# A two-layer hybrid decoder step on one core: the per-layer embeddings' product computed in the projection stage instead of the mix stage

## The chip, the cores and the metric

The kernel runs on one core of one Trainium2 chip. The metric is the device time of one execution in microseconds (us). Engines are named as in the profile: PE (TensorE) multiplies matrices, DVE, ACT and POOL work on vectors, SP issues transfers; "SPq", "ACTq" and so on are the engines' own instruction queues. All data are fp32.

## What is computed

Two layers, each over 1,024 prompt rows and 8 sample rows of width 1,024. The part of a layer that matters here:

```
z   = x @ W_in                                  # combined projection, 8 prompt tiles + 1 sample tile
...                                             # attention, mLSTM, short convolution give y
h1  = LayerNorm(alpha * x + y @ W_out)
moe = HierMoE(h1)                               # 32 experts, top 2 of one group
ple = (p @ W_pe) * sigmoid(h1 @ W_pg)           # per-layer embeddings, p: rows x 256, W_pe: 256 x 1024
x'  = LayerNorm(alpha * h1 + moe + ple)
```

p and W_pe are inputs of the layer, so p @ W_pe can be computed before h1 is known. The sum alpha * h1 + ple is called BASE.

## The kernel before

The rows are cut into 9 tiles: 8 prompt tiles of 128 rows (TP = 8) and the sample tile (LAST = 8, 8 rows). Each layer is a chain of phases, and each phase ends with a barrier of all engines. PE's order within a phase is written out by hand, and every engine works through its own program in order, with semaphores between them.

**Projection** (`stream_project_prepare`, from L238). A loop over t normalises and transposes the rows of tile t, multiplies them with W_in in five column chunks (`projected`, L524), and works between the chunks on tile u = t - 1: latents, queries, keys, values of the attention (L553 to L607), and a chunk of the mLSTM recurrence. Layer 0 begins by loading a tile of x, the gains and the first chunk of W_in on SP. Layer 1 also gathers the experts' rows of each token (POOL, L495) and adds them on DVE (L725); PE runs four `kept_busy` matmuls of the identity (L235) before its first transposes (`rows_turned(0)`, L509). At the end of the loop (tile 7's attention inputs, the sample tile's latents, the final state at L614) there are further `kept_busy` matmuls, 1, 1 and 5. SP then stores queries, loads the first head pair for the attention (L221 to L230), stores the last chunk's Y (L454) and the sample's Z (L457), and waits for all stores (L458 to L466).

**Mix** (`mix_route_experts`, from L1922). y @ W_out, the first layer norm, the router's logits, and a first gate. W_pe is loaded at L2090 by SP, the tiles of p at L2501 by ACT. The *early* tiles (0, 1, 2, 3, the sample tile, 4) then each go through: gate matmuls on PE (L2280, 32 records a tile, sigmoid on ACT); two transposes of p (`p_turned`, L2247) and ACT's copy of them; the product with W_pe (`embeddings`, L2296, 4 matmuls in 8 records a tile; L2190 for the sample tile); on DVE the product times the sigmoid (L2844) and the sum with alpha * h1 (L2847); ACT's store of BASE (L2542). Beside this DVE computes the routing table, POOL scatters every token's row to the experts' buffer XR (L2171, 18 scatters), and SP loads the first experts' weights and then, once XR has landed, the first experts' rows (L2094).

PE goes on with `rows_turned` (L2257) as soon as these rows are there. The *deferred* tiles (5, 6, 7) are done in six halves among the experts' quads (four blocks of 32 rows): a half's gate (`deferred_gate`, L2306, 16 records), the quad's first product (`gate_up`, L2390, 64 records), the previous quad's second product (`down`, L2410, 32 records), and the half's product with W_pe (`deferred_embedding`, L2315, 4 records). There are 5 buffers for experts' weights. Three are free at the beginning; the others lie over the gate's weights and the embeddings' buffers and are filled only after the last half (SP waits at L2142). The order of SP's loads comes from a planned list of due times (L2120 on).

Of the kernel before, what the change touches and what calls it, by code (L numbers as in the profile page):

```python
# [12 lines left out]
P = 128  # L13
# [191 lines left out]
ZB = 2  # L205

# [31 lines left out]
def stream_project_prepare(nc, d, layer, ident, cache, first):  # L238
# [5 lines left out]
    with Phase(nc) as ph:  # L244
# [12 lines left out]
        if entry:  # L257
            zero = ph.sb("pj_zero", [P, D])
            zero_stored = d["sw"]["zero_stored"]
        else:  # L260
            r1 = ph.sb("pj_r1", [P, D])
            r2 = ph.sb("pj_r2", [P, D])

# [55 lines left out]

        zp = [ph.ps(f"pj_zp{i}", [P, 512]) for i in range(ZB)]  # L320
        f = [ph.ps(f"pj_f{i}", [P, 512]) for i in range(6)]

        loaded, z_stored, y_kept = ph.sem2("loaded"), ph.sem2("z_stored"), ph.sem2("y_kept")
        rows_in = d["sw"]["rows_in"]
# [31 lines left out]
        with nc.Block() as block:  # L356
            @block.sync
            def _(sp):
# [13 lines left out]

                def first_pair_loaded():
# [3 lines left out]
                    first.load_qk(sp, d, 0)  # L377
                    sp.wait_ge(turned, 2 * NT)
# [11 lines left out]
                if entry:  # L390
                    sp.dma_start(ident[:, :], d["c_ident"]).then_inc(d["sw"]["ident_loaded"], 16)
                load(0)
                if not entry:
                    sp.wait_ge(rows_in, 32 * NT * (layer - 1) + 32)
# [23 lines left out]
                for t in range(NT):  # L418
                    u = t - 1
                    if t + 3 < NT:  # L420
                        load(t + 3)
                    if is_chunk(u):
                        latents_stored(u, P)
# [28 lines left out]
                    if is_chunk(u):  # L452
                        sp.wait_ge(y_ready, u + 1)
                        sp.dma_start(d["Y"][rows(u), CONVW + H * VD:], y[:, :]).then_inc(y_stored, 16)  # L454
                    if t == LAST:
                        sp.wait_ge(z_ready, NZ * LAST + SBANKS)
                        sp.dma_start(d["Z"][PAD + SEQ:PAD + SEQ + DECB], z[0:DECB, LAST % 2, :]).then_inc(z_stored[LAST % 2], 16)  # L457
# [6 lines left out]
                for s in range(2):  # L464
                    sp.wait_ge(y_kept[s], 16 * len(range(s, NT, 2)))
                    sp.wait_ge(z_stored[s], 16 * len(range(s, NT, 2)))  # L466

            @block.gpsimd
            def _(pool):
# [16 lines left out]
                for t in range(NT):  # L486
# [7 lines left out]
                    for k, r in ((0, r1), (1, r2)):  # L494
                        pool.indirect_dma_start(r[0:n, :], None, d["YR"], bass.IndirectOffsetOnAxis(ap=row[0:n, k, t:t + 1], axis=0),  # L495
                                                bounds_check=XROWS - P - 1, oob_is_err=True).then_inc(rows_in, 16)

            @block.tensor
            def _(pe):
# [110 lines left out]
                def state_turned():  # L610
                    pe.wait_ge(st_out, TP)
                    pe.wait_ge(z_ready, NZ * LAST + SBANKS)
                    for h in range(NH):
                        last = pe.transpose(zp[0][0:VX, h * P:(h + 1) * P], state[:, h // 2, (h % 2) * VX:(h % 2 + 1) * VX], ident[:, :])  # L614
# [30 lines left out]

                def part(t, pos):
# [5 lines left out]
                if not entry:  # L652
                    pe.wait_ge(added, 1)
                    kept_busy(pe, f[0][:, :], ident, 4)
                else:
                    pe.wait_ge(d["sw"]["ident_loaded"], 16)
                rows_turned(0)
                for t in range(NT + 1):
                    u = t - 1
                    part(t, 0)  # L660
                    if t == 1:
                        pe.wait_ge(mp_loaded, 80)
                        pe.wait_ge(ml_loaded, 48)
                        pe.wait_ge(started, 13)
                    if is_chunk(u):
                        queries_keys_turned(u)
                    part(t, 1)
                    if is_tile(u):
                        latents_turned(u)
                    part(t, 2)  # L670
# [13 lines left out]
                    if is_chunk(u):  # L684
                        values(u)
                        if t == LAST:
                            pe.wait_ge(q_out, 2 * u + 2)
                            kept_busy(pe, f[4][:, :], ident, 1)
# [8 lines left out]
                    if u == LAST:  # L697
# [2525 lines left out]
```

## Time and profile before

| | us |
|---|---|
| median of 3 runs | 2395.8 (2395.1 to 2400.8) |
| the profiled execution | 2399.43 |
| its span in the trace | 2396.9 |
| mean granted clock of PE, share of full speed | 0.988 |

Two to three us of an execution lie outside its span. A matmul of 128x128 by 128x512 in fp32 appears as two records; a group's mean duration of a record is longer than the distance from one record to the next, since matmuls overlap. In the timeline several records of a line stand in one row, with their count behind "x"; in brackets is PE's idle time before the row and what ended it. "L12" is a line of the kernel.

### The profile page before, as it was taken

The page shows a single profiled execution, that of the slowest core. Times are in us where ns is not written, and L with a number is a line of the kernel's source. Part 1 is how long each engine was busy: PE and PEld are TensorE (multiplying, and loading weights), DVE is VectorE, ACT ScalarE, POOL GpSimd, SP SyncE. Part 2 cuts the span into 40 slices and gives each one's busy share as a digit, 9 for nine tenths or more (in the row PEclk, how much of TensorE's full clock was granted, in tenths as well). Part 3 has the DMA queues.
Part 4 walks back from the last instruction along what each step waited for, and adds up shares of the span by engine and source line. Part 5 has one row for each costly group of instructions (what it writes and reads, how often), then busy time and mean ns, then how long its engine had stood idle before and what let it go on. Part 6 is the DMA issues. An engine that isn't in the chain of part 4 may idle for free. (4 is left out here: it accounts for less than half of the span.)

```text
span 2396.9 us, 39431 instructions
## 1 busy us (share of the span) xinstructions
PE 2238.1 (93%) x14524; PEld 1161.0 (48%) x14524; DVE 1162.3 (48%) x2954; ACT 729.7 (30%) x1454; POOL 336.6 (14%) x514
## 2 busy tenths in 40 slices
PE   7999997989999999999699999788999999999986
PEld 3555554657455443333255555455655544333333
DVE  3454545765786322222445554566668762222226
ACT  2555554543211111000145554544423011110012
POOL 1021006830000300000100000197000020000012
PEclk9999999999999999999899999999999999999998
DMA  9467117643520969999752422575424147899976
GB/s 353 162 247 263 60 55 200 165 118 121 197 58 5 359 243 376 416 420 416 276 190 94 126 68 62 143 201 135 149 75 151 31 170 294 331 400 421 420 320 251
DMA packets 229640, 511.85 MB, mean 214 GB/s; under 512 B 60614, under 2 KB 138382, under 8 KB 204088
## 3 DMA queue, kind: packets, MB, share of 16 engines
q1 hardware_dynamic: 181192, 385.63, 44.6%
q0 software_dynamic: 27136, 85.62, 10.1%
q10 hardware_dynamic: 21120, 38.07, 4.3%
q8 instruction: 117, 1.92, 0.3%
q14 instruction: 75, 0.61, 0.1%
HBM read 382.90 MB, written 126.32 MB: 212 GB/s over the span
## 5 line engine op out<-in xcount | busy, mean ns | idle before, releaser
L524 PE MATMUL pj_zp<-pj_w,pj_xT 128*128 128x512 f32 (+1 forms) x1280 | 503.8, 541 | 8.7 <-DMA pj_w<-in_w_in 8.6
L524 PEld LDWEIGHTS pj_zp<-pj_w,pj_xT 128*128 128x128 f32 x1280 | 225.4, 192 | 206.5 <-issue 191.4
L2390 PE MATMUL op_bank<-ex_wgu,h 128*32 128x512 f32 x2688 | 298.5, 600 | 11.0 <-DMA ex_wgu<-in_e_up 10.1
L2208 PE MATMUL op_bank<-op_wout,op_hT 128*128 128x512 f32 x512 | 224.9, 597 | 1.5 <-DVE op_hT L2691 1.5
L2390 PEld LDWEIGHTS op_bank<-ex_wgu,h 128*32 128x32 f32 x2688 | 86.6, 111 | 207.5 <-issue 204.5
L2952 DVE TENSOR_TENSOR ex_h<-ex_sil,op_bank 128x256 f32<-128x256 f32 x42 | 17.7, 422 | 348.5 <-ACT ex_sil L2589 348.5
L2208 PEld LDWEIGHTS op_bank<-op_wout,op_hT 128*128 128x128 f32 x512 | 96.7, 192 | 117.2 <-issue 115.1
L2410 PE MATMUL op_bank<-ex_wd,ex_hT 128*32 128x512 f32 x1344 | 149.5, 593 | 2.6 <-DVE ex_hT L2961 1.4
L1283 ACT ACTIVATE at_p<-at_s,at_nmx 128x640 f32<-128x640 f32 (+7 forms) x128 | 94.8, 740 | 160.1 <-DVE at_nmx L1246 159.7
L2589 ACT ACTIVATE ex_sil<-op_bank 128x256 f32<-128x256 f32 x42 | 16.1, 383 | 414.9 <-PE op_bank L2390 414.9
L2280 PE MATMUL op_bank<-op_wpg,op_hT 128*128 128x512 f32 x256 | 112.7, 593 | 0.0
L1193 PE MATMUL at_tp<-ident,at_p 128*128 128x128 f32 x576 | 88.4, 281 | 25.5 <-DVE at_pT L1252 22.4
L2171 POOL DMA_INDIRECT scratch_XR<-h,route_row x36 | 36.6, 1018 | 510.5 <-DVEq L2916 500.1
L1244 DVE TENSOR_REDUCE at_mx<-at_s 128x1 f32<-128x640 f32 (+7 forms) x128 | 97.0, 758 | 4.4
L982 ACT ACTIVATE pj_z<-pj_zp 128x512 f32<-128x512 f32 (+1 forms) x80 | 43.2, 540 | 178.0 <-PE pj_zp L524 178.0
L2410 PEld LDWEIGHTS op_bank<-ex_wd,ex_hT 128*32 128x32 f32 x1344 | 44.6, 110 | 101.9 <-issue 95.9
L495 POOL DMA_INDIRECT pj_r<-scratch_YR,route_row x18 | 18.9, 1051 | 533.0 <-DMA scratch_YR<-op_hT 346.4
L1193 PEld LDWEIGHTS at_tp<-ident,at_p 128*128 128x128 f32 x576 | 62.8, 141 | 54.7 <-issue 49.7
L1183 PE MATMUL at_s<-first_qk 96*128 96x512 f32 (+3 forms) x192 | 76.9, 516 | 8.9 <-PEq L116 8.9
L2306 PE MATMUL op_bank<-op_wpg,op_hT 128*128 128x512 f32 x192 | 84.4, 593 | 0.0
L1242 DVE TENSOR_TENSOR at_s<-at_s,at_mask 128x128 f32<-128x128 f32 x128 | 38.1, 297 | 90.3 <-PE at_s L1183 89.3
L2280 PEld LDWEIGHTS op_bank<-op_wpg,op_hT 128*128 128x128 f32 x256 | 48.2, 191 | 57.4 <-issue 57.2
(496 smaller groups left out, 3451.8 us busy)
## 6 DMA issues: line engine op xcount, KB each, us to landing
ex_wgu<-in_e_gate SPq DMA_DIRECT2D x64, 1024.0 KB, 13.2
ex_wgu<-in_e_up SPq DMA_DIRECT2D x64, 1024.0 KB, 15.3
ex_wd<-in_e_down SPq DMA_DIRECT2D x64, 1024.0 KB, 18.1
h<-scratch_XR SPq DMA_DIRECT2D x42, 512.0 KB, 17.2
scratch_XR<-pj_zero POOLq DMA_DIRECT2D x38, 512.0 KB, 7.8
pj_w<-in_w_in SPq DMA_DIRECT2D x8, 2048.0 KB, 19.0
pc_ckv<-in_cache_ckv SPq DMA_DIRECT2D x200, 64.0 KB, 1.9
cv_cch<-scratch_Z POOLq DMA_DIRECT2D x48, 256.0 KB, 4.3
```

Source lines behind the costliest of these rows:

```text
L524: last = pe.matmul(zp[c % ZB][:, 0:cn], xT[:, t % 2, k, :], w[:, k, c0:c0 + cn], start=(k == 0), stop=(k == KC - 1), skip_group_check=True)
L982: act.activation(z[:, t % 2, c0:c0 + cn], zp[c % ZB][:, 0:cn], ACT.Copy).then_inc(z_ready, 1)
L1183: last = pe.matmul(scores_of(n)[:, c:min(c + 512, width)], queries(j, s)[:, qb * P:(qb + 1) * P], keys(j, s)[:, c:min(c + 512, width)], st ...
L1193: last = pe.transpose(tp[e][:, kb % 4, :], probs[small(n)][units[n][1]][:, kb, :], ident[:, :])
L1242: st.did(dve.tensor_tensor(diag, diag, mask[:, :], ALU.add))
L1244: st.did(dve.tensor_reduce(mx[:, k:k + 1], out[:, 0:(qb + 1) * P], AX.X, ALU.max))
L1283: act.activation(probs[small(n)][s][:, 0:qb + 1, :].rearrange("p b n -> p (b n)"), scores_of(n)[:, 0:(qb + 1) * P], ACT.Exp, bias=nmx[:, k ...
L2208: last = pe.matmul(op[n][:, :], hT[:, t, c, :], wout[:, c, n * 512:(n + 1) * 512], start=(c == 0), stop=(c == KC - 1))
L2280: last = pe.matmul(gpair[i % 2][n][:, :], hT[:, t, c, :], wpg[:, c, n * 512:(n + 1) * 512], start=(c == 0), stop=(c == KC - 1))
L2306: last = pe.matmul(dbank[:, :], hT[:, DEFERRED[j], c, :], wpg[:, c, n * 512:(n + 1) * 512], start=(c == 0), stop=(c == KC - 1))
L2390: last = pe.matmul(gu[q % 2][part], xT[q % 2][:, c, part], wgu[s][:, :, c, :], start=(c == 0), stop=(c == KC - 1), skip_group_check=True)
L2410: last = pe.matmul(yp[n][part, :], heT[:, q % 2, c, part], wd[s][:, c, n * 512:(n + 1) * 512], start=(c == 0), stop=(c == 1), skip_group_c ...
```

## The change

W_pe is loaded and p @ W_pe computed in the projection, tile by tile, and kept in a scratch tensor PLE (PLES for the sample tile) in the chip's memory; the mix loads it from there.

- **Head of the projection**, both layers: SP loads all of W_pe and the first three tiles of p right behind the first tile of x, ahead of the gains and W_in. PE does six transposes and 12 matmuls (`head_products`) before `rows_turned(0)`; layer 1's four `kept_busy` matmuls go. ACT copies the results out, in layer 1 half of them ahead of the first layer norm's steps, and stores three tiles of PLE. In layer 1 SP waits for the first of the two gathers only.
- **Tail**: five tiles of p and W_pe are loaded during t = 6 and t = 8. Fourteen pieces, `fill(0)` to `fill(13)`, stand among the last instructions of PE's loop and in place of its `kept_busy` matmuls: 12 transposes, 20 matmuls, one sample product. ACT copies each out and stores five tiles of PLE and PLES; SP's final waits count these stores.
- **SP's last stores**: the sample's Z is stored behind the last V store, the last Y between the two loads of the first head pair.
- **Mix**: the loads of W_pe and p, the transposes, copies and products with W_pe go. ACT loads tiles of PLE into the place of W_pe, two ahead, the later ones behind a store of BASE. DVE multiplies the sigmoid with that buffer. PE waits no more for DVE between tiles, and `gates(1, 1)` is cut in two around the routing's two small matmuls.

```diff
+PLE_HEAD = 3
+PLE_TAIL = TP - PLE_HEAD
+PLE_TURNS = -(-(PLE_TAIL + 1) // 2)
+PLE_FILLS = PLE_TURNS + 2 * PLE_TAIL + 1
...
+                def values_of_chunk_stored(u):
+                    sp.wait_ge(y_ready, u + 1)
+                    sp.dma_start(d["Y"][rows(u), CONVW + H * VD:], y[:, :]).then_inc(y_stored, 16)
...
                     first.load_qk(sp, d, 0)
+                    values_of_chunk_stored(TP - 1)
...
                 load(0)
+                load_head()
                 if not entry:
-                    sp.wait_ge(rows_in, 32 * NT * (layer - 1) + 32)
+                    sp.wait_ge(rows_in[0], 16 * NT * (layer - 1) + 16)
...
+                    if t == LAST:
+                        sp.wait_ge(z_done, NZ * LAST)
+                        load_tail_w(1)
...
+                    if t == 0:
+                        sp.wait_ge(ple_stored, 16 * PLE_HEAD)
...
+                        sp.wait_ge(z_ready, NZ * LAST + SBANKS)
+                        sp.dma_start(d["Z"][PAD + SEQ:PAD + SEQ + DECB], z[0:DECB, LAST % 2, :]).then_inc(z_stored[LAST % 2], 16)
...
+                    if t + 2 == LAST:
+                        load_tail_p()
+                        load_tail_w(0)
...
+                def head_products():
+                    pe.wait_ge(head_in, 32)
+                    for j in range(PLE_HEAD):
+                        for c in range(2):
+                            last = pe.transpose(f[j // 2][:, (2 * (j % 2) + c) * P:(2 * (j % 2) + c + 1) * P], p_head[:, j, c::2], ident[:, :])
+                        if j % 2 == 1 or j == PLE_HEAD - 1:
+                            last.then_inc(head_turned, 1)
+                    for k in range(2 * PLE_HEAD):
+                        j, n = divmod(k, 2)
+                        if k % 4 == 0:
+                            pe.wait_ge(head_pT, j // 2 + 1)
+                        for c in range(2):
+                            last = pe.matmul(head_banks[k][:, :], pT_head[:, j, c, :], wpe_head[:, c, n * 512:(n + 1) * 512], start=(c == 0), stop=(c == 1))
+                        last.then_inc(head_done, 1)
...
+                def fill(k):
+                    bank = zp[k % 2]
+                    if k < 2:
+                        pe.wait_ge(z_ready, NZ * LAST + 1 + k)
+                    else:
+                        pe.wait_ge(fill_out, k - 1)
+                    if k < PLE_TURNS:
+                        if k == 0:
+                            pe.wait_ge(tail_p_in, 16 * len(p_parts))
+                        for i in range(2 * k, min(2 * k + 2, PLE_TAIL + 1)):
+                            for c in range(2):
+                                at = 2 * (i % 2) + c
+                                last = pe.transpose(bank[:, at * P:(at + 1) * P], p_tail(i)[:, c::2], ident[:, :])
+                    elif k < PLE_FILLS - 1:
+                        j, n = divmod(k - PLE_TURNS, 2)
+                        if j == n == 0:
+                            pe.wait_ge(tail_w_in, 32)
+                        for c in range(2):
+                            last = pe.matmul(bank[:, :], pT_tail[:, j, c, :], wpe_tail[c][:, n * 512:(n + 1) * 512], start=(c == 0), stop=(c == 1))
+                    else:
+                        for c in range(2):
+                            for part, cols in sample_parts():
+                                last = pe.matmul(bank[part, 0:SCOLS], pT_tail[:, PLE_TAIL, c, 0:SROWS], wpe_tail[c][:, cols],
+                                                 start=(c == 0), stop=(c == 1), skip_group_check=True)
+                    last.then_inc(fill_done, 1)
...
-                    pe.wait_ge(added, 1)
-                    kept_busy(pe, f[0][:, :], ident, 4)
-                else:
+                if entry:
                     pe.wait_ge(d["sw"]["ident_loaded"], 16)
+                head_products()
                 rows_turned(0)
+                pe.wait_ge(head_out, 2)
...
-                            kept_busy(pe, f[4][:, :], ident, 1)
+                            fill(0)
+                            fill(1)
...
+                        fill(7)
                         state_turned()
+                        fill(8)
                     if t == LAST:
-                        kept_busy(pe, f[4][:, :], ident, 1)
+                        fill(2)
+                        fill(3)
                     if is_tile(u):
                         queries_turned(u)
+                    if t == LAST:
+                        fill(4)
                     if u == LAST:
-                        kept_busy(pe, zp[1][:, :], ident, 5)
+                        for k in range(9, PLE_FILLS):
+                            fill(k)
...
+                def load_embedding(i):
+                    t = (EARLY + DEFERRED)[i]
+                    buf, src = (emb[:, i % 2, :], d["PLE"][rows(t)]) if t < TP else (emb[:, i % 2, 0:SCOLS], d["PLES"])
+                    act.dma_start(buf, src).then_inc(emb_in[i % 2], 16)
...
-                        sp.wait_ge(late_emb, HALVES)
+                        sp.wait_ge(late_mul, HALVES)
...
-                pe.wait_ge(l_ready, NT)
-                p_turned(0)
-                p_turned(1)
-                embeddings(0)
                 gates(1, 0)
+                gates(1, 1, range(0, KC // 2))
+                pe.wait_ge(r_loaded, CONSTS)
                 pe.wait_ge(r_ready, 1)
-                pe.wait_ge(pT_ready, 2)
                 pe.matmul(bank[6][:, 0:NT * NE], ones[:, :], OS[:, :, :].rearrange("p t e -> p (t e)"), start=True, stop=True)
                 pe.matmul(bank[7][:, 0:NT * NE], before[:, :], OS[:, :, :].rearrange("p t e -> p (t e)"), start=True, stop=True).then_inc(r_pe, 1)
-                gates(1, 1)
-                embeddings(1)
+                gates(1, 1, range(KC // 2, KC))
...
-                    if quads[0] < HALVES:
-                        deferred_embedding(quads[0])
-                    else:
+                    if quads[0] >= HALVES:
...
+                    if i + 2 < NT:
+                        load_embedding(i + 2)
...
-                        st.did(TT(half, op[n][:, :], half, ALU.mult))
+                        st.did(TT(half, emb[:, i % 2, n * 512:(n + 1) * 512], half, ALU.mult))
```

## Rows read from the trace of the kernel before

**Rows 1.** The page, part 1: busy time, share of the span, instructions.
```profile
PE 2238.1 (93%) x14524; PEld 1161.0 (48%) x14524; DVE 1162.3 (48%) x2954; ACT 729.7 (30%) x1454; POOL 336.6 (14%) x514
```

**Rows 2.** Groups by line and shape on PE: busy, mean ns, idle before them and its releasers.
```profile
L2296 PE MATMUL op_bank<-op_wpe,op_pT 128*128 128x512 f32 x80 | 36.0, 593 | 0.0
...
L2315 PE MATMUL op_bank<-op_wpe,ms_C 128*128 128x512 f32 x48 | 23.8, 619 | 0.0
...
L2247 PE MATMUL op_bank<-ident,op_p 128*128 128x128 f32 x36 | 7.9, 302 | 5.7 <-DVEq L2929 2.9 <-ACT op_pT L2531 2.2 <-DVE op_L L2735 0.6
...
L2190 PE MATMUL op_bank<-op_wpe,op_pT 128*32 128x256 f32 x32 | 2.1, 385 | 0.0
```

**Rows 3.** PE's timeline, layer 0, mix: start, duration, instruction, idle before it.
```profile
839.39 0.39 PE L2247 MATMUL op_bank<-ident,op_p 128*128 128x128 f32 x2
839.61 3.60 PE L2296 MATMUL op_bank<-op_wpe,op_pT 128*128 128x512 f32 x8
843.05 1.05 PE L2257 MATMUL op_bank<-ident,h 128*128 128x128 f32 x8
```

**Rows 4.** What SP's queue waited for, 780 to 860 us: total, times, longest.
```profile
SPq L2094 <- DMA scratch_XR<-h,route_row: 35.6, 1, 35.6
```

**Rows 5.** One line's instructions: row loads L2094 (820 to 846), base stores L2542 (795 to 840).
```profile
L2094 SPq DMA_DIRECT2D h<-scratch_XR x4: 342/388/432, 827.8 to 844.1; - x4
...
DMA to landing us min/median/max: 3.6/4.0/5.6
...
L2542 ACTq DMA_DIRECT2D scratch_BASE<-op_sig x4: 332/776/1296, 799.1 to 839.8; - x4
...
DMA to landing us min/median/max: 3.2/6.9/9.8
```

**Rows 6.** Windows: stretch, its length, busy time by engine, granted clock, DMA share, GB/s.
```profile
4.00:16.00 12.00, 1.94 (x8) 1.57 (x8) 4.42 (x8) 2.64 (x4) 0.00 (x0) 1.00 1.00 344
800.00:815.00 15.00, 15.00 (x37) 6.72 (x36) 2.51 (x3) 0.93 (x2) 10.50 (x11) 1.00 1.02 410
815.00:828.00 13.00, 13.00 (x105) 6.50 (x103) 2.96 (x5) 2.13 (x5) 0.00 (x0) 1.00 1.02 407
860.00:1085.00 225.00, 218.12 (x1670) 83.30 (x1668) 57.91 (x100) 20.88 (x30) 0.00 (x0) 1.00 0.95 387
1000.00:1085.00 85.00, 82.54 (x748) 30.77 (x740) 26.07 (x47) 2.68 (x7) 0.00 (x0) 1.00 1.01 420
```

**Rows 7.** PE's waits in the deferred and expert stretch of layer 0, 860 to 1112 us.
```profile
PE op_bank L2390 <- DMA ex_wgu<-in_e_up: 5.4, 2, 2.7
```

**Rows 8.** PE's timeline at the head of the projection, layer 0, then layer 1.
```profile
11.72 1.94 PE L509 MATMUL pj_f<-ident,first_qk 128*128 128x128 f32 x8 [11.72 <-DVE first_qk L748]
16.08 4.63 PE L524 MATMUL pj_zp<-pj_w,pj_xT 128*128 128x512 f32 x5 [2.41 <-DMA pj_w<-in_w_in]
...
1168.20 5.20 PE L235 MATMUL pj_f<-ident 128*128 128x512 f32 x8 [12.60 <-DVE first_qk L725]
...
1181.21 15.82 PE L524 MATMUL pj_zp<-pj_w,pj_xT 128*128 128x512 f32 x32 [4.36 <-DMA pj_w<-in_w_in]
1198.90 3.27 PE L524 MATMUL pj_zp<-pj_w,pj_xT 128*128 128x512 f32 x7 [1.87 <-DMA pj_w<-in_w_in]
```

**Rows 9.** PE's timeline at the tail of the projection, layer 0, then layer 1.
```profile
347.27 1.02 PE L235 MATMUL pj_f<-ident 128*128 128x512 f32 x2
349.00 0.30 PE L590 MATMUL pj_f<-ident,ml_rows 100*128 100x100 f32 x1 [0.71 <-ACT ml_rows L1057]
...
362.71 1.08 PE L607 MATMUL pj_f<-ident,mp_q 128*96 128x128 f32 x8 [1.60 <-DVE mp_q L856]
363.63 4.46 PE L235 MATMUL pj_zp<-ident 128*128 128x512 f32 x10
371.70 0.67 PE L1183 MATMUL at_s<-first_qk 96*128 96x512 f32 x1 [3.61 <-PEq L116]
...
1540.33 2.04 PE L1183 MATMUL at_s<-first_qk 96*128 96x512 f32 x2 [5.25 <-PEq L116]
```

More of the change, by code:

```diff
@@ L451, in _ @@
                         first_pair_loaded()
[L452 to L457, printed above, removed]
+                    if 0 <= u < TP - 1:
+                        values_of_chunk_stored(u)
                 sp.wait_ge(c_stored, 32 * NT)
@@ L667, in _ @@
                     part(t, 1)
+                    if u == LAST:
+                        fill(5)
                     if is_tile(u):
                         latents_turned(u)
+                    if u == LAST:
+                        fill(6)
                     part(t, 2)
@@ L1083, in _ @@
                 act.dma_start(d["QT"][:, :, rows(LAST, DECB)].rearrange("h p n -> p h n"), qT[:, :, 0:DECB]).then_inc(q_last, 16)
+                for k in range(9, PLE_FILLS):
+                    filled_out(k)
 PAIRS = H // 2
@@ L2087, in _ @@
                     if t == 2:
-                        for buf, src in ((wpe[:, :, :].rearrange("p k n -> p (k n)"), of_layer(d["w_pe"], layer).rearrange("(p k) n -> p (k n)", k=2)),
-                                         (idx[:, :], d["c_idx"]), (valid[:, :], d["c_valid"]), (before[:, :], d["c_before"]), (part[:, :], d["c_part"])):
+                        for buf, src in ((idx[:, :], d["c_idx"]), (valid[:, :], d["c_valid"]), (before[:, :], d["c_before"]), (part[:, :], d["c_part"])):
                             sp.dma_start(buf, src).then_inc(r_loaded, 16)
@@ L2240, in logits_turned @@
                     pe.matmul(lb[:, 0:NR], lT[:, :], fold[:, :], start=True, stop=True).then_inc(lb_done, 1)
-                def p_turned(k):
-                    pe.wait_ge(p_loaded[k % 2], 16 * (k // 2 + 1))
-                    if k:
-                        pe.wait_ge(pT_ready, k)
-                    for c in range(2):
-                        last = pe.transpose(ptp[:, c, :], pp[:, k % 2, c::2], ident[:, :])
-                    last.then_inc(pt_done, 1)
                 def rows_turned(q):
@@ L2270, in first_gate, with gates @@
                         last.then_inc(g_done, 1)
-                def gates(i, n):
+                def gates(i, n, chunks=range(KC)):
                     t = EARLY[i]
@@ L2307, in deferred_gate @@
                     last.then_inc(late_gate, 1)
-                def deferred_embedding(h):
-                    j, n = divmod(h, 2)
-                    pe.wait_ge(late_sig, h + 1)
-                    if h == 0:
-                        pe.wait_ge(pT_ready, NT)
-                    for c in range(2):
-                        last = pe.matmul(dbank[:, :], pTd[:, j, c, :], wpe[:, c, n * 512:(n + 1) * 512], start=(c == 0), stop=(c == 1))
-                    last.then_inc(late_emb, 1)
                 pe.wait_ge(step.loaded, 192)
@@ L2507, in _ @@
                     if t == SAMPLE_PARTS + 1:
-                        act.wait_ge(s_ready, 1)
-                        for k in range(2):
-                            load_p(k)
+                        for i in range(2):
+                            load_embedding(i)
                     if t + 2 < NT:
@@ L3126, in decoder_trunk @@
                         ("Y", (ROWS, D)), ("QT", (H, QK, ROWS)), ("KT", (H, QK, ROWS)), ("V", (ROWS, H * VD)),
[L3127 removed]
+                        ("BASE", (ROWS, D)), ("PLE", (ROWS, D)), ("PLES", (P, SCOLS)), ("DECAY", (NH, P))):
         d[name] = nc.dram_tensor(f"scratch_{name}", shape, F32, kind="Internal").ap()
```

177 lines of the change are left out of this document (101 added, 76 removed).

## The prediction

> **What bounds the kernel now.** The first view is the page's share of the span: PE is busy 93% of it [rows 1], which invites the reading that whatever leaves PE leaves the time. Three further views test this. The groups by shape say what there is to take away in the two mix stages together: 36.0 us of products with W_pe at L2296, 23.8 at L2315, 7.9 of transposes with 5.7 of idle time before them, 2.1 for the sample tiles [rows 2]. PE's timeline shows where the early part ends: the last transposes at 839.39, the last product at 839.61, and the experts' first rows at 843.05 with no idle time before them [rows 3], so there PE is late, not the data. How early the data are is in the queue's waits: SP stands 35.6 us for the scatter into XR [rows 4] and issues the row loads at 827.8; they land 3.6 to 5.6 us later [rows 5], at 831.4 at the earliest. PE's lead over the data is thus only 843.05 - 831.4 = 11.6 us, against some 23 that the change takes out. The windows say why the scatter ends so late: the transfers' share is 1.02, 407 to 410 GB/s, throughout 800 to 828; later it is 0.95 over 860 to 1085 and 1.01 from 1000 on at 420 GB/s [rows 6]. So the mix is bound by PE with transfers close behind, while head and tail of the projection are bound by chains in which PE takes part [rows 8, 9].
>
> **The Trainium skill** ("Perfetto Trace Analysis", Identifying the Most-Contended Engine) says that matmul busy time is no good measure of how near PE is to its limit, and prefers the weight loads' share; that is 48% here [rows 1]. Were PE the only limit, as the 93% suggests, all of its removed work would count, 2 x (23.1 + 11.9) us, and the time would be about 2353 us; by that page the figure promises no such thing, and the waits and windows agree with it [rows 4 to 6].
>
> **The change part by part, per layer.**
>
> *Mix, early part.* PE loses five tiles of 3.44 us (from 839.61 to 843.05 [rows 3]), 17.2; half of the sample's 2.1, 1.0; nine tiles' transposes at 0.22 (839.39 to 839.61 [rows 3]), 2.0; and half the 5.7 of idle time [rows 2], 2.9. That is 23.1, and PE stands before the rows at 819.9. The table, DVE's work on which doesn't depend on these products except through the first tile's gate, and the start of the scatter I cost at no change. But the loads of PLE tiles and earlier BASE stores now run while the scatter does; the loads of W_pe and p that go came before it. A tile is 0.52 MB; five of them before the scatter ends are 2.6 MB, at 410 GB/s [rows 6] 6.4 us. The bounds are no delay (free share) and 11.6 us of it (the whole lead gone). BASE stores that share the queues land in 3.2 us at best and 9.8 at worst [rows 5], so traffic is felt, and I take 6.4: scatter done at 834.2, rows at 837.8, gain 5.3. PE then idles 18 us. After 12.60 us of idle time eight filler records took 5.20 us, and after the initial idle eight transposes 1.94 against 1.05 warm [rows 3, 8]; a record pair of L2296 is 0.86, so the filler should take 3.44. The restart costs 1.8 on the one and 0.9 on the other, and I take 2.3. **Net -3.0** a layer, bounds +2.3 (no gain) and -9.3 (all of the lead).
>
> The Trainium skill ("DMA: Bandwidth & Descriptors", Where 436 GB/s comes from) puts the memory's limit for one core at about 358 GB/s; 2.6 MB would then cost 7.3 us instead of 6.4 and the gain would be 4.4. The 410 and 420 GB/s of these windows lie above that figure, so the row decides.
>
> *Mix, deferred and expert part.* Six halves of L2315, 23.8 / 12 = 2.0 us each with their start, of which the first also covers the wait for the hidden rows: 10.6 saved if PE alone counts. The transfers' idle share over 860 to 1085 is 5%, 11 us [rows 6], and no faster PE can save more than its part of that; PE already waits 5.4 us here for weights [rows 7]. I give back half, 5.5, and charge three more PLE tiles less the ones hidden, 1.3: **-4.2** a layer. Bounds -1 and -10.6. DVE's multiplication from the buffer instead of PSUM, and the ACT loads' issue, I cost at nothing, as DVE and ACT have idle time around them; if not, SP's wait at L2142 for the last half is what is late next.
>
> *Head, layer 0.* 1.44 MB (W_pe and three tiles of p) go ahead of W_in. At 344 GB/s over 4 to 16 us [rows 6] the first chunk lands 4.2 us later than at 16.08 [rows 8], at 20.3. PE's products take 12 x 0.86 = 10.3, the six transposes 0.7, ACT's copy between them and the cold start some 2.8: 13.8. The inputs (2.0 MB with the tile of x, 5.7 us at that rate, after some 4 for the issues and the landing) are there at about 9.8, so the products end at 23.6, and `rows_turned(0)` with its copy, some 2, brings `projected(0)` to 25.6. Before, it began at 16.08 but cold: 4.63 us for five records that are worth 2.15 [rows 8], so in effect at 18.6. **+7.0**, bounds +4.5 (inputs and clock better by 2.5) and +9. PE's wait for the first two copies holds only `projected(0)`, which has just waited longer for W_in. SP's new wait for three PLE stores at t = 0 holds the loads of cache pages and the stores of that step, all far ahead of their readers; without that cover the whole of it would be some 3 us, once a layer.
>
> *Head, layer 1.* The products take the place of fillers that took 5.20 from 1168.20 [rows 8]; PE waited 4.36 for W_in at 1181.21 and 1.87 at 1198.90. The products end near 1179.5, ACT's copies push the first layer norm to the same time, and W_in's first chunk lands 3.5 us later by the 1.44 MB at 410 GB/s, less some 2 by SP's shorter wait; later chunks, for which PE waits as well, keep part of it: **+3.0**, bounds 0 and +6.
>
> *Tail.* From 347.27 [rows 9] PE has 20.8 us up to the end of the last filler (363.63 + 4.46), of which fillers are 6.3 and five idles 5.05 (0.71 the first, 1.60 the last). There stay 9.5, and the fills add 20 x 0.86 + 1.0 + 6 x 0.22 = 19.5. With 0.5 not covered PE ends at 376.8. Then come ACT's copy, the store's landing and the barrier: 4.4, between the 3.61 that follow the last filler today and 6. Attention starts at 381.2 against 371.70: **+9.5** in layer 0, bounds +7 and +12. In layer 1 it starts at 1540.33, 1.6 later in its phase, so **+7.9**, bounds +5 and +10.5. Each fill waits for ACT's copy of the one before the last, and ACT's queue carries its own chain between them; I count that within the 0.5. The reordered stores of Y and Z shorten a wait that is now shorter than the fills; I cost them at nothing. SP's move past its queue of small loads costs nothing either: what it issues earlier is 1.3 MB of W_pe and p at t = 6, behind a store and with a full tile of PE work before its first reader.
>
> **The sum.** 7.0 + 3.0 + 9.5 + 7.9 = +27.4; 2 x (3.0 + 4.2) = -14.4; +13.0 against the profiled execution's 2399.4, so 2412.4. That execution is 3.6 above the median, hence 2408.8 for the median.
>
> **The rivals.**
>
> *PE sets the pace of the whole mix (faster).* The scatter keeps its end at 827.8 because its queue gets its share whatever ACT loads, and weights arrive in time. Then the early part gains 11.6 less 2.3 and the experts 10.6, 2 x 19.9 = 39.8; with +27.4 that is 12.4 less, 2383. It decides at the first row load: issued at 828 and not later than 830, and no more weight waits than before. The idle 5% and the free lead speak for it; the 1.02 against. Chance 0.20.
>
> *The scatter is not delayed, the experts stay bound by their weights (no change).* 2 x (9.3 + 4.2) = 27.0 against 27.4: 2396. Chance 0.14.
>
> *The head is hidden (no change).* PE was waiting for W_in in both layers [rows 8]; if W_in's chunks come no later and the products fill that wait, +10.0 falls away: 2399. The share of transfers there leaves little. Chance 0.08.
>
> *Transfers take all (slower still).* The delay eats the lead, restart included, and the experts gain nothing: +27.4, 2423. Chance 0.12.
>
> That the change does not do what it says I give no chance: the work is moved explicitly.
>
> **How the numbers follow.** About 0.3%, 7.2 us, can be told from no change. The forecast has 0.46. Slower is 0.46 + 0.12, same 0.14 + 0.08, faster 0.20. The extremes of the bounds are 2373 (+16.5 and -39.8) and 2436 (+37.5 and +2.6), but all would have to fall on one side; from the first rival's 2383 to the last one's 2423, a little beyond at both ends, 2381 to 2425, holds 8 in 10. The sum's own range is 2400 to 2418.
>
> **What would show it.** Right: PE idle for 10 to 20 us before the experts' first rows, row loads issued near 834, PE's clock lower there; attention's first matmul in layer 0 near 388 on the new clock of the run (7 from the head, 9.5 from the tail); the expert stage shorter by under 6 us. Wrong: row loads still at 828 after allowing for the head's and tail's shift; an expert stage shorter by 9 or more; a tail that ends as now; `projected(0)` of layer 0 before 20 us.

## The result and the profile after

The changed kernel takes 2427.3 us (2426.9 to 2429.4) where the kernel before took 2397.4 in the same comparison: a ratio of 1.0125, 95% interval 1.0108 to 1.0143, some 30 us. The forecast was 2408.8, in a range of 2381 to 2425. The profiled execution took 2427.72, its span 2426.0, 29.1 more than before.

PE's line on the page hardly changes: its busy time is 3.1 us less [rows 1], as the work has moved and not gone, and took the place of fillers besides.

```profile
PE 2235.0 (92%) x14488; PEld 1158.9 (48%) x14488; DVE 1161.7 (48%) x2954; ACT 747.6 (31%) x1481; POOL 336.1 (14%) x514
```

Where the 29.1 us are is read from the start of the same instruction in both timelines. First PE's timeline at the head of the projection, layer 0 and then layer 1:

```profile
9.11 1.52 PE L702 MATMUL pj_f<-ident,pc_kr 128*128 128x128 f32 x6 [9.11 <-DMA pc_kr<-in_p_all]
...
24.95 24.27 PE L577 MATMUL pj_zp<-pj_w,pj_xT 128*128 128x512 f32 x56 [1.37 <-ACT pj_xT L1076]
...
1184.01 1.56 PE L702 MATMUL pj_f<-ident,pc_kr 128*128 128x128 f32 x6 [12.80 <-DMA pc_kr<-in_p_all]
...
1198.48 1.16 PE L562 MATMUL pj_f<-ident,first_qk 128*128 128x128 f32 x8 [1.23 <-DVE first_qk L851]
1200.46 14.35 PE L577 MATMUL pj_zp<-pj_w,pj_xT 128*128 128x512 f32 x32 [0.82 <-ACT pj_xT L1076]
1218.00 4.54 PE L577 MATMUL pj_zp<-pj_w,pj_xT 128*128 128x512 f32 x6 [3.19 <-DMA pj_w<-in_w_in]
```

L702 is the turning of p, L577 the product with W_in. It begins at 24.95 (at 16.08 before, but with a cold clock [rows 8]); by the last values of the phase (L638, at 352.87 against 346.41) the head has cost 6.5 us. In layer 1 the products wait 12.80 for p and W_in's chunks still come late (3.19). Then the starts of attention, again in both layers:

```profile
386.86 5.72 PE L1337 MATMUL at_s<-first_qk 96*128 96x512 f32 x8 [4.05 <-PEq L116]
...
1568.80 4.18 PE L1337 MATMUL at_s<-first_qk 96*128 96x512 f32 x6 [4.96 <-PEq L116]
```

They stood at 371.70 and 1540.33 [rows 9]. And the mix of layer 0, from W_out's last full tile to the second row tile of the experts:

```profile
735.77 15.67 PE L2355 MATMUL op_bank<-op_wout,op_hT 128*128 128x512 f32 x32 [2.13 <-DVE h L2793]
...
825.41 14.00 PE L2419 MATMUL op_bank<-op_wpg,op_hT 128*128 128x512 f32 x32
859.24 1.97 PE L2396 MATMUL op_bank<-ident,h 128*128 128x128 f32 x8 [19.83 <-DMA h<-scratch_XR]
861.00 8.19 PE L2431 MATMUL op_bank<-op_wpg,op_hT 128*128 128x512 f32 x16
869.02 1.06 PE L2396 MATMUL op_bank<-ident,h 128*128 128x128 f32 x8
```

PE finishes its early tiles at about 839.4 and stands for 19.83 us; the first rows come at 859.24, which is 16.19 later than before [rows 3], when attention was 15.16 later. Counted from the start of attention PE is through 18.8 us sooner than before, and its rows come 1.0 later. POOL's first scatter, before and after, shows that the scatter begins 19.9 us later, 4.7 more than attention's shift:

```profile
790.11 1.09 POOL L2171 DMA_INDIRECT scratch_XR<-h,route_row  x1 [250.66 <-DVEq L2916]
```

```profile
809.97 1.09 POOL L2318 DMA_INDIRECT scratch_XR<-h,route_row  x1 [254.42 <-DVEq L2999]
```

What PE waits for is seen in SP's waits between 770 and 880 us, and in the landing of the row loads (L2241), and of ACT's loads of the product (L2603) between 790 and 850:

```profile
SPq L2241 <- DMA scratch_XR<-h,route_row: 43.4, 1, 43.4
```

```profile
L2241 SPq DMA_DIRECT2D h<-scratch_XR x4: 343/383/422, 855.6 to 861.2; - x4
...
DMA to landing us min/median/max: 3.6/5.8/10.7
```

```profile
L2603 ACTq DMA_DIRECT2D op_emb<-scratch_PLE x5: 450/1001/1582, 794.8 to 843.7; - x5
...
DMA to landing us min/median/max: 4.7/9.4/14.0
```

SP's wait for the scatter is 43.4 us instead of 35.6 [rows 4], and the loads of half a megabyte that are new here take 9.4 us in the median. The windows around it (length, busy times by engine, granted clock, share of the transfers, GB/s):

```profile
809.00:824.00 15.00, 15.00 (x71) 6.69 (x73) 6.90 (x17) 0.31 (x1) 10.98 (x11) 1.00 1.01 397
824.00:840.00 16.00, 15.41 (x60) 6.65 (x52) 6.08 (x9) 2.31 (x5) 7.01 (x8) 1.00 1.02 416
840.00:856.00 16.00, 0.00 (x0) 0.00 (x0) 2.52 (x3) 0.04 (x1) 0.00 (x0) 0.59 0.90 364
1000.00:1100.00 100.00, 97.82 (x892) 35.40 (x884) 28.18 (x50) 3.45 (x9) 0.00 (x0) 1.00 1.01 413
```

At 1.01 and 1.02 the transfers are as full as before [rows 6]. The granted clock (1.00 is its level of 2.4 GHz, 0.50 that of 1.2 GHz) is 1.00 in these windows but for the one in which PE does nothing, where its mean is 0.59. PE's waits from there to the end of the layer:

```profile
PE op_bank L2396 <- DMA h<-scratch_XR: 19.8, 1, 19.8
PE op_bank L2493 <- DMA ex_wgu<-in_e_up: 5.7, 3, 4.1
PE op_bank L2513 <- DMA ex_wd<-in_e_down: 5.4, 3, 2.3
```

Waits for experts' weights are 11.1 us where they were 6.5 (5.4 of it in [rows 7], 1.1 for the second weights): 4.6 of the 11.9 us that PE no longer works there are spent standing.

Put together, with each step measured as a difference of starts (layer 1's phase begins 15.4 us later, its first load at 1174.09 against 1158.71):

| step | forecast | layer 0 | layer 1 |
|---|---|---|---|
| head of the projection | +7.0, +3.0 | +6.5 | +5.1 |
| tail | +9.5, +7.9 | +8.7 | +8.0 |
| attention to the experts' first rows | -5.3 | +1.0 | -0.3 |
| first rows to the end of the layer | -4.2, and +2.3 for the clock | -0.8 | +2.7 |

The four steps of both layers come to 30.9; the last stage gives 1.8 back.

### The profile page after: what moved, and what is told of

It reads as the page before. It is cut to its first block and busy times, and to the rows that moved or that the text cites. A ratio compares the mean times of both kernels' runs of the same rounds, so it can differ in the third digit from the quotient of the medians.

```text
span 2426.0 us, 39398 instructions
## 1 busy us (share of the span) xinstructions
PE 2235.0 (92%) x14488; PEld 1158.9 (48%) x14488; DVE 1161.7 (48%) x2954; ACT 747.6 (31%) x1481; POOL 336.1 (14%) x514
## 5 line engine op out<-in xcount | busy, mean ns | idle before, releaser
L577 PE MATMUL pj_zp<-pj_w,pj_xT 128*128 128x512 f32 (+1 forms) x1280 | 501.2, 538 | 5.5 <-DMA pj_w<-in_w_in 3.2
L577 PEld LDWEIGHTS pj_zp<-pj_w,pj_xT 128*128 128x128 f32 x1280 | 224.0, 191 | 201.9 <-issue 193.0
L2493 PE MATMUL op_bank<-ex_wgu,h 128*32 128x512 f32 x2688 | 300.1, 601 | 12.6 <-DMA ex_wgu<-in_e_up 11.5
L2396 PE MATMUL op_bank<-ident,h 128*128 128x128 f32 x336 | 48.6, 290 | 46.0 <-DMA h<-scratch_XR 39.4
```

The lines of the kernel that those rows point to most:

```text
L577: last = pe.matmul(zp[c % ZB][:, 0:cn], xT[:, t % 2, k, :], w[:, k, c0:c0 + cn], start=(k == 0), stop=(k == KC - 1), skip_group_check=True)
L2396: last = pe.transpose(tpe[c // 4][:, c % 4, :], xe[q % XSLOTS][:, c::KC], ident[:, :])
L2493: last = pe.matmul(gu[q % 2][part], xT[q % 2][:, c, part], wgu[s][:, :, c, :], start=(c == 0), stop=(c == KC - 1), skip_group_check=True)
```

## The experiments

Each ratio is to the kernel before on the same chip, whose median there was 2400 to 2402 us; the expectations count from 2397, so a time may look 4 us too long, and the ratio then counts for more. Theory A is the account above: the projection pays all of the time, and the mix gives nothing back since transfers take what PE gives. The first two kernels take the change apart.

**The projection alone**: the changed file with the mix of before, which computes the product once more.

> The changed kernel's projection (head, tail, stores of the product, reordered stores) with the mix of before, which computes the product once more and reads nothing of the scratch tensor. Theory A (the mix gains nothing, the projection costs all): attention's first matmul 15.2 us later in layer 0 and 28.1 in layer 1 in sum, the time about 2397 + 28 = 2425 us, within 4 of the changed kernel. Rival B (the projection costs less than that and the mix of the change loses the rest to transfers): below 2415.

Measured: 2425.8 us, ratio 1.0102 (1.0076 to 1.0128). That is 24 us of the 30; rival B's 2415, a ratio of 1.0074 to 2397.4, lies just outside. Attention starts 14.9 us later in layer 0 and 23.6 in layer 1, where theory A had 15.2 and 28.1. Most of the missing 4.5 is the expert stage of layer 0, which took 3.3 us less here than in the trace of the kernel before, with the same code.

**The mix alone**: the file of before with the changed mix; as nothing computes the product ahead of it, the mix loads rows of y_all in its place.

```diff
-buf, src = (emb[:, i % 2, :], d["PLE"][rows(t)]) if t < TP else (emb[:, i % 2, 0:SCOLS], d["PLES"])
+buf, src = (emb[:, i % 2, :], d["y_all"][rows(t)]) if t < TP else (emb[:, i % 2, 0:SCOLS], d["y_all"][0:P, 0:SCOLS])
```

> The mix of the change with the projection of before; the loads of the product's tiles have the same size and time but come from another tensor of rows, so the values of the per-layer embeddings are not the reference's (and layer 1's routing differs). Theory A (transfers take all that PE gives back): experts' first rows in layer 0 at 843 to 845, its end within 1 us of before, time 2397 +- 4. Rival B (PE set the pace of the mix, the loss lies in the projection alone or in its after-effects): rows 8 to 11 us earlier, 2375 or less.

Measured: ratio 1.0001 (0.9989 to 1.0012). SP's first row load and PE's first row tile in layer 0:

```profile
836.78 1.29 SPq L2088 DMA_DIRECT2D h<-scratch_XR  x3
```

```profile
840.51 1.97 PE L2243 MATMUL op_bank<-ident,h 128*128 128x128 f32 x8 [20.22 <-DMA h<-scratch_XR]
```

The row load stood at 827.8 [rows 5]. PE, ahead of time without the products, stands 20.22 us. Its rows come 2.5 us earlier than before: theory A had them no earlier, rival B 8 to 11 earlier, and the 2.5 are gone again by the end. Some 32 us of PE's work per layer are gone (17.2 + 1.0 + 2.0 + 11.9) and the time is the same: this is theory A's half of the matter, shown without the projection. The two halves together are 1.0103; the 0.0022 that are missing to 1.0125 lie within the intervals.

**What delays the scatter**: the changed kernel without the seven later loads in each mix.

```diff
-                    if i + 2 < NT:
-                        load_embedding(i + 2)
```

> The changed kernel without the seven later loads of the product's tiles in each mix; the buffers of the first two tiles are used again for all, so these embeddings' values are not the reference's. Theory A (these loads hold up the scatter by 7.9 us, and the experts' weights follow the rows): scatter 37 to 39 us long from its first instruction to the first row load instead of 45.6, experts' first rows some 7 us earlier in each layer, and the experts' weights 3.7 us earlier by the missing 1.6 MB; 2427 - 14 to -20 = 2407 to 2413. Rival B (the weights' stream decides whenever the rows come): rows earlier, but the end of each mix unmoved, 2420 to 2427. Rival C (the scatter was slow for another reason, such as earlier base stores): scatter still above 43 us.

Measured: 2413.9 us, ratio 1.0046 (1.0033 to 1.0059); that is 13 us below the changed kernel by the times, and 19 by the two ratios. In layer 0:

```profile
849.43 1.30 SPq L2241 DMA_DIRECT2D h<-scratch_XR  x3
```

```profile
853.04 1.97 PE L2396 MATMUL op_bank<-ident,h 128*128 128x128 f32 x8 [14.22 <-DMA h<-scratch_XR]
```

From POOL's first scatter (809.37) to this row load are 40.1 us; in the changed kernel they are 45.6 (809.97 to 855.59), in the one before 37.7 (790.11 to 827.85). So 5.5 of the 7.9 us are the loads. The other 2.4 are left when they are gone; base stores, which a faster PE brings into this time, were not taken away by themselves, so that they are the cause is only argued. Rivals B and C both fall: the end follows the rows, and the scatter is faster. The stage behind the rows is shorter too, by 3.0 us in layer 0 and 2.1 in layer 1.

**A later start that the prediction did not have**: the changed kernel with the first two loads issued elsewhere.

```diff
+                        for i in range(2):
+                            sp.dma_start(emb[:, i, :], d["PLE"][rows(EARLY[i])]).then_inc(emb_in[i], 16)
...
-                    if t == SAMPLE_PARTS + 1:
-                        for i in range(2):
-                            load_embedding(i)
```

> The changed kernel with the first two loads of the product's tiles issued by SP at t = 2 of the mix instead of by ACT beside the sample's stores at t = 6. Theory A (these 1 MB hold up the sample's stores and the load of the last tile of y behind them: 2.1 us of wait at W_out's product and 1.7 of slower clock): wait below 0.6, logits and scatter 4 us earlier in each layer, 2427 - 8 = 2419. Rival B (the wait only moves, or the end of the mix is set by the weights): 2425 to 2429.

Measured: 2422.0 us, ratio 1.0084 (1.0060 to 1.0108): between the theories by the time, on A's side by the ratio, so the records decide. W_out's last full tile has no wait before it and its 32 records take 14.00 again (15.67 at 735.77 above, after 2.13 of idle time):

```profile
733.45 14.00 PE L2357 MATMUL op_bank<-op_wout,op_hT 128*128 128x512 f32 x32
747.28 1.05 PE L2331 MATMUL op_bank<-ident,op_y 128*128 128x128 f32 x8
```

The logits come 4.0 us earlier in layer 0, and the scatter with them (805.95 against 809.97). From attention's first matmul to the first scatter are 418.0 us here in layer 0 and 417.6 in layer 1; in the changed kernel they are 423.1 and 422.2, in the one before 418.4 and 418.6. So these loads have to do with the later start. The way in which theory A has them act is not shown. By it the 1 MB on ACT's queue (at 719.7, where 0.26 MB of p was loaded before) holds up the sample's stores, for which SP waits before it loads the last tile of y; and in layer 0 of the changed kernel SP does load it 6.0 us after it issued the last store, instead of 3.7 in the kernel before. But the gap is 6.8 in the order alone (below), with the loads of p as before, and W_out's product waits 1.1 there. The last store and the load, first in the order alone, then in the changed kernel:

```profile
701.01 0.62 SPq L2086 DMA_DIRECT2D out_m_s<-ms_c  x1
707.78 0.33 SPq L1501 DMA_DIRECT2D op_y<-scratch_Y  x1
```

```profile
717.03 0.64 SPq L2234 DMA_DIRECT2D out_m_s<-ms_c  x1
723.01 0.33 SPq L1655 DMA_DIRECT2D op_y<-scratch_Y  x1
```

Over the layers of all traces, the last tile of y has landed 9.0 to 11.6 us after that store was issued where p is loaded beside it (16 readings, mean 10.5), 11.0 to 12.5 where 1 MB is (10 readings, mean 11.8), and 9.2 in both layers of this kernel, where nothing is. So part of the wait comes with the loads of p too, in many executions; the trace of the kernel before happens to show none of it. From attention to the first scatter are 418.4 to 421.5 us where p is loaded there (8 readings, mean 419.6: the kernel before, the projection alone, the order alone and the narrow deferred products), and 420.2 to 423.6 where the product is (10 readings, mean 422.4). Some 3 us a layer is thus what the change adds.

**The clock**: the changed kernel with 22 fillers in the wait.

```diff
+                kept_busy(pe, bank[2][:, :], ident, 22)
                 rows_turned(0)
```

> The changed kernel with 22 filler matmuls of the identity (19 us) where PE waits for the experts' first rows. Theory A (the idle time of 19.8 us only cools the clock): the first transposes 1.1 instead of 2.0 us, the first half gate 7.0 instead of 8.2, PE 2 us ahead per layer and the first weight buffers free 2 us sooner; 2427 - 4 = 2423. Rival B (the weights' stream sets the end all the same): 2427. Rival C (the cold clock is the main loss of the mix): 2415 or less.

Measured: 2425.1 us, ratio 1.0095 (1.0075 to 1.0115), which excludes rival C, by the ratio just barely (2415 is 1.0074 to 2397.4); A and B it doesn't tell apart, as B fits by the time and A by the ratio. PE's timeline of layer 0:

```profile
860.39 1.16 PE L2396 MATMUL op_bank<-ident,h 128*128 128x128 f32 x8 [1.11 <-DMA h<-scratch_XR]
861.39 7.03 PE L2431 MATMUL op_bank<-op_wpg,op_hT 128*128 128x512 f32 x16
```

The first transposes take 1.16 instead of 1.97, the half gate 7.03 instead of 8.19: 2.0 us by the records, where the sum had 2.3. The stage from there to the end is 2.2 us shorter in layer 0 and 1.6 in layer 1, which fits theory A, though one trace is not sure to 2 us there.

**What PE's time is worth in the expert stage**: the kernel before with narrow deferred products.

```diff
-last = pe.matmul(dbank[:, :], pTd[:, j, c, :], wpe[:, c, n * 512:(n + 1) * 512], start=(c == 0), stop=(c == 1))
+last = pe.matmul(dbank[:, 0:32], pTd[:, j, c, :], wpe[:, c, n * 512:n * 512 + 32], start=(c == 0), stop=(c == 1))
```

> The kernel before, with the deferred halves' products with W_pe cut from 512 to 32 columns; the rest of the bank keeps the gate's sums, so three tiles' embeddings are not the reference's. About 1.4 us of PE less per half, 8.6 per layer. Theory A (in the expert stage PE's time is free, the weights' stream sets the end): 2 us or less per layer, 2393 to 2398 where before is 2397. Rival B (PE-bound): 17 us less, 2380.

Measured: ratio 0.9962 (0.9950 to 0.9974), 9 us less. Neither theory: some 16 us of PE's work bring about half of themselves. That half is what the prediction had taken for this stage; A's "free" is too strong.

**The early products, narrow**: the same cut at L2296.

> The kernel before, with the early tiles' products with W_pe cut from 512 to 32 columns (five tiles' embeddings are not the reference's): 13.5 us of PE less per layer ahead of the experts, and no load added. Theory A (PE is 11.6 us behind the rows; only base stores that come sooner press on the scatter, by some 2 us): first rows 8 to 11 us earlier, then PE waits for them; the end follows, 2397 - 16 to -22 = 2375 to 2381. Rival B (the weights set the end whenever the rows come): 2390 to 2397. It tells what the early part is worth if nothing has to be loaded for it.

Measured: ratio 0.9970 (0.9956 to 0.9985), 7 us less by the ratio and 4 by the medians. This excludes theory A's 16 to 22, but the kernel does not answer its question. Its PE waits in layer 0, 775 to 1160 us, show waits that the edit left in:

```profile
PE op_bank L2247 <- DVEq L2929: 6.1, 1, 6.1
PE op_bank L2247 <- DMA op_p<-in_p_all: 3.3, 1, 3.3
```

The products were cut, and PE now waits 6.1 for DVE's table (1.45 before) and 3.3 for the tiles of p; so a part of the removed work went into waits. How much of it did in the other executions is not shown: the profiled one took 2408.1 us, the longest of nine with a median of 2397.5.

**The order of the last stores**: the changed kernel with Y's and Z's stores as before.

> The changed kernel with the stores of the last Y and the sample's Z in the old order. The prediction's term is nothing: the product's last store lands later than both, so attention starts as before, 2427 +- 2. Rival: Y's store, which SP waited 6.8 us for before, lands last again, attention 1 to 4 us later in each layer, 2429 to 2435.

Measured: ratio 1.0120 (1.0099 to 1.0142); attention starts at 386.82 against 386.86. The term is nothing, as predicted.

**A smaller version.** The rows say where moved work is free: the first pieces in the tail stand in idle gaps and in place of fillers, and PE's early part in the mix is 11.6 us behind the rows, so that as much can go, if no load meets the scatter. So only tiles 0 and 1 are moved, to the tail alone, and are loaded ahead of the scatter:

```diff
+PRE = 2
+PLE_FILLS = 1 + 2 * PRE
...
+        emb = (place.at("op_emb0", R_B1, [P, D]), step.C[:, :, :].rearrange("p v n -> p (v n)"))
...
+                sp.wait_ge(h1_ready, NT)
+                for i in range(PRE):
+                    sp.dma_start(emb[i][:, 0:D], d["PLE"][rows(i)]).then_inc(emb_in[i], 16)
                 sp.wait_ge(turn_ready, 1)
...
+                gates(2, 0)
+                gates(2, 1)
+                gates(3, 0)
+                pe.wait_ge(r_ready, 2)
+                p_turned(P_ORDER.index((2, 0)))
+                embeddings(2)
```

> The kernel before with only tiles 0 and 1 of the product moved, to the projection's tail alone: five fills (four transposes, eight matmuls) in gaps and in place of fillers there, no head work, nothing of it for the sample or the other tiles. In the mix the two tiles are loaded by SP into places that are free by then, ahead of the scatter, so that no load meets it; PE does the gates of tiles 1, 2 and half of 3 before it needs the table. Theory A (the change loses by what the head and the last part of the tail cost, and by loads beside the scatter and the sample's stores; PE's lead of 11.6 us over the rows is real): attention at most 2 us later, PE 8 to 9 us sooner at the rows and not yet waiting for them, 2 x (8 - 2) = 12 less, 2386 where before is 2398 (ratio 0.993 to 0.997). Rival B (the end of the mix does not follow the rows; the early cut of the products gained only 4): 2394 to 2402.

Measured: ratio 1.0022 (1.0013 to 1.0031), slower. PE's timeline shows a wait of the new order's own:

```profile
797.82 0.39 PE L2319 MATMUL op_bank<-ident,op_p 128*128 128x128 f32 x2
807.66 6.34 PE L2370 MATMUL op_bank<-op_wpe,op_pT 128*128 128x512 f32 x8 [9.45 <-ACT op_pT L2609]
```

ACT was to copy tile 2's turned p behind the sigmoid of tile 3, and that waits for a base store to land. So the copy goes ahead of that wait, and the tail keeps seven fillers instead of three:

```diff
-KEPT = 3
+KEPT = 7
...
+                    if i == 3:
+                        p_copied(P_ORDER.index((2, 0)))
+                        p_copied(P_ORDER.index((3, 0)))
                     if i >= 2:
                         act.wait_ge(base_stored[i % 2], 16 * (i // 2))
                     sigmoid(i, 0)
-                    if i == 3:
-                        p_copied(P_ORDER.index((2, 0)))
-                    if i >= 3:
+                    if i >= 4:
                         p_copied(P_ORDER.index((i, 0)))
```

> As the kernel with two tiles moved, with ACT's copies of the turned p of tiles 2 and 3 ahead of its wait for tile 1's base store (behind it they kept PE waiting 9.5 us a layer and cooled its clock), and seven fillers instead of three at the tail's end, so that PE is warm when attention starts. Theory A: PE 9 to 12 us sooner at the rows than in that version, first rows 4 to 8 us earlier than before the change, 2401 - 10 to -16 where before is 2401 (ratio 0.993 to 0.996). Rival B (the weights set the end, or another wait takes the place): ratio 0.999 or more.

Measured: 2382.7 us, ratio 0.9925 (0.9911 to 0.9939), faster than both the kernel before and the changed one. Attention's first matmul, the products of tiles 2 and 4, and the first rows in layer 0:

```profile
372.69 3.26 PE L1250 MATMUL at_s<-first_qk 96*128 96x512 f32 x10 [2.21 <-PEq L116]
...
796.31 3.70 PE L2370 MATMUL op_bank<-op_wpe,op_pT 128*128 128x512 f32 x8 [0.86 <-ACT op_pT L2609]
...
831.58 3.60 PE L2370 MATMUL op_bank<-op_wpe,op_pT 128*128 128x512 f32 x8
835.01 1.05 PE L2329 MATMUL op_bank<-ident,h 128*128 128x128 f32 x8
```

Attention starts 1.0 later but warm, its first ten records taking 3.26 us (the changed kernel's first eight take 5.72), and is over at 536.59, as before (536.50): the fillers only make up for the later start. The rows come 8.0 earlier than before [rows 3], again with no idle time before them, and layer 1's attention is 6.5 earlier. The two loads of the product are issued at 750.2 and 750.6, 40 us before the scatter begins. The scatter takes 39.2 us where it took 37.7, and its row load is at 829.49, 1.6 later than before, which is still ahead of PE.

Whether the order alone does this was tried on one chip with a repeat: the kernel before with the same order in its mix and no product moved.

> The kernel before with only the order of the last two-tile version in the mix (gates of tiles 2 and half of 3 before PE needs the table, ACT's copies of tiles 2 and 3 ahead of its wait for a base store); no product is moved. Theory A (that version gains by the 8 us of products and transposes that left the early part): this one gains only the 1.45 us of wait for the table per layer and the 1 or 2 that stands behind it, 0 to 4 us, ratio 0.998 to 1.000. Rival (the order makes the gain): ratio 0.995 or less.

> The last two-tile version once more, on the same chip as the version with its order alone: ratio 0.991 to 0.994 again, if its gain is no matter of the chip.

Measured: ratio 1.0000 (0.9989 to 1.0010) for the order alone, 0.9930 (0.9914 to 0.9947) for the two tiles. The moved work makes the gain; the new order by itself gives nothing.

## Why the prediction was off

**Right in mechanism and size**: the tail (+9.5 and +7.9 against +8.7 and +8.0), the head of layer 0 (+7.0 against +6.5), the reordered stores (nothing), the clock after the wait (2.3 against 2.0). That PE would stand before the experts' first rows, since these come with the scatter, held too. That the wait is 19.8 us where 18 were expected is partly luck: on the old clock PE was through at 824.2 instead of 819.9, and the rows came at 844.1 instead of 837.8.

**The step that failed** is "Mix, early part", which put the start of the scatter at no change and priced only five loads beside it. The projection came out 0.9 us above its +27.4, the two mixes 17.0 above their -14.4, and 11.3 of these lie in this step. The row load was forecast at 834.2 and comes at 855.59, on the old clock 840.4. First, "the start of the scatter I cost at no change": in the two profiled executions it moved by 4.7 us in layer 0 and 3.7 in layer 1 beyond attention's shift, some 8 of the 16 us by which the span missed the forecast (+29.1 for +13.0). The two first loads, of which the prediction had only said that the old ones "came before", have a part in it: without them the shift is gone. By the mean of the other traces some 3 us a layer belong to the change, and the rest to differences between executions; how the loads lengthen the wait for the last tile of y stays open. None of the rivals had this wait. Second, the delay of the scatter was 7.9 and 8.0 us for a term of 6.4: the loads cost 5.5, about what they were priced at, and the rest had no price, as "earlier BASE stores" stand in that paragraph without a number. After both, 11.6 us of lead in layer 0 were used up by 12.6, and the gain of 5.3 became a loss of 1.0.

**The head of layer 1** was under-sized, 5.1 for 3.0: p and W_pe were issued early (1174.5), beside the gathers, but p took 9.0 us to land and PE began only at 1184.0. The products end at 1197.2, on the old clock 1181.9 where 1179.5 was forecast, and layer norm and W_in come behind them. That the gathers slowed p is not shown.

**The expert stage** was forecast at -4.2 and +2.3 for the clock, -1.9 together; it is -0.8 in layer 0 and +2.7 in layer 1. For the kernel before half of PE's time counts here, as the narrow products show. What the change adds beside it is the restart of 2.0 and the last loads of the product, some 2 to 3 by the kernel without them. These three nearly cancel, so the stage as a whole gives nothing. One trace does not measure it closer: the same code takes 312.4 to 315.7 us here in six readings (two layers each of the kernel before, the projection alone and the order alone). The -0.8 and the +2.7 lie within that spread, and so layer 1's miss of 4.6 us stays open for the greater part.

The rival "transfers take all" (2423, chance 0.12) comes nearest: its mix gives nothing, which is what the mix alone measures. The rival "PE sets the pace of the whole mix" is excluded by the same run. The limit of some 358 GB/s for one core that the Trainium skill states ("DMA: Bandwidth & Descriptors", Where 436 GB/s comes from) is exceeded here again, with 416 GB/s over 824 to 840 and 413 over 1000 to 1100; the measurement decides.

## What to carry to other kernels

Before work is moved off an engine, ask in each stage how far the engine is behind its data, and move no more than that; beyond it only the costs of the new place are left. A moved product comes back as a load, and the load must be placed like an instruction: here 1 MB beside four small stores went with a scatter that began some 3 to 5 us later, and the loads beside the scatter made it 5.5 longer, while the kernel that loaded two tiles ahead of the scatter came out faster. In an engine that works in order, a short copy behind a long wait is as late as the wait. Before a wait of 2 us in one trace is put down to an edit, look for the same wait in traces without that edit.

## What was not expected of the hardware

How long small stores take to land varies from one execution to the next by as much as many an edit is worth: with the loads of p beside them, SP's wait for the sample's stores was over 3.6 to 4.2 us after the last of them was issued in some layers, and 6.5 to 6.9 after it in others. Half-megabyte loads beside the scatter took 4.7 to 14.0 us to land, and the scatter of one layer 44.5 to 46.0 us with such loads, 39.5 to 40.1 without the seven later ones, and 37.1 to 38.3 in the mix of before.
